# An earlier start of the expert dot products in a hybrid decoder layer, with uneven top-k halves

## The diff under test

The fixed count of 256 steps to a front becomes a table of stage widths for each front (mixer groups, pairs, projection, first half, second half). An offset in the old stages is scaled to the new width. Chunk 0's second half has 56 steps, and the first dot stands at its first step (before: 24 dots, in the last 24 of its 42 steps). Chunk 1's front has 240 steps, those of chunks 2 and 3 have 256; their halves have 34 and 48, or 36 and 48 steps. `PAIRED` goes from 800 to 816, so 16 pairs more are gathered as two short rows. Sizes are also made to follow `CHUNK`, which is 2 tiles everywhere, as before; VectorE waits once more in each scan, on a bank of TensorE's results.

```diff
-STEPS = UNITS * TOPK
-PAIRED = 800
+PAIRED = 816
-EARLY = 24
-PAIRS = NC * STEPS
+CHUNK = (2, 2, 2, 2)
+PAIRS = TILES * TILE
+WIDTHS = ((128, 28, 16, 42, 56), (118, 24, 16, 34, 48)) + ((128, 28, 16, 36, 48),) * 2
+EARLY = 56
+BEGIN = [EARLY + sum(map(sum, WIDTHS[1:c])) - (0 if c else sum(WIDTHS[0])) for c in range(NC)]
+END = EARLY + sum(map(sum, WIDTHS[1:]))
+EDGES = (0, ATC, ATW, ATD, ATD + PD, ATD + 2 * PD)
...
-        def step(c, off):
-            return EARLY + (c - 1) * STEPS + off
+def step(c, off):
+    stage = max(n for n in range(5) if EDGES[n] <= max(off, 0))
+    length = EDGES[stage + 1] - EDGES[stage]
+    return BEGIN[c] + sum(WIDTHS[c][:stage]) + (off - EDGES[stage]) * WIDTHS[c][stage] // length
...
 def share_of_pe(p):
-    at, off = divmod(p - EARLY, STEPS)
-    if at == NC - 1:
+    if p >= END:
         return 0.6
+    c, off = position(p)
     if off < ATC:
-        return 0.4 if off % PA >= 19 else 0.0
+        return SHARES[c][0] if off % PA >= 19 else 0.0
     if off < ATW:
         return 0.0
     if off < ATD:
-        return 0.4
-    return 0.75 if off < ATD + 30 else 1.0
+        return SHARES[c][1]
+    return SHARES[c][2] if off < ATD + 30 else SHARES[c][3]
+
+SHARES = ((0.0, 0.0, 0.0, 1.0),) + ((0.4, 0.4, 0.75, 1.0),) * 3
...
+                if s == 1:
+                    emptied(dve, c, j * MA + 10)
                 dve.tensor_tensor(y, yt1[:, :], zs[:, t, gg * GW:(gg + 1) * GW], ALU.mult)
...
-                o = step(c, ATD)
+                o = place(c, ATD)
                 if c + 1 < NC:
-                    weave(o + 5, front_dt(c + 1), 5)
-                until(o + 5)
-                weave(o + PD, front_d(c, 0), 40)
-                weave(o + 2 * PD, front_d(c, 1), 40)
+                    weave(o(5), front_dt(c + 1), 5)
+                until(o(5))
+                weave(o(PD), front_d(c, 0), 18 * CHUNK[c] + 4)
+                weave(o(2 * PD), front_d(c, 1), 18 * CHUNK[c] + 4)
```

More of the change, by code:

```diff
@@ L18 @@
 NT = T // P
-NC = SEQ // T
+CHUNK = (2, 2, 2, 2)
+NC = len(CHUNK)
+TILES = SEQ // P
+FIRST = [sum(CHUNK[:c]) for c in range(NC + 1)]
 WINDOWS = (2, 4, 8, 16)
@@ L63, with position @@
 ATD = ATW + PW
+EDGES = (0, ATC, ATW, ATD, ATD + PD, ATD + 2 * PD)
[3 more added lines that the diff above has]
+    return BEGIN[c] + sum(WIDTHS[c][:stage]) + (off - EDGES[stage]) * WIDTHS[c][stage] // length
+def position(p):
+    c = max(c for c in range(NC) if BEGIN[c] <= p)
+    at = p - BEGIN[c]
+    for stage, width in enumerate(WIDTHS[c]):
+        if at < width:
+            return c, EDGES[stage] + at * (EDGES[stage + 1] - EDGES[stage]) // width
+        at -= width
 def step_of_v(q):
@@ L70, in step_of_v, with made_main, made_turn, ordinals @@
     return min(q + LEAD, PAIRED)
+DECAYS = (7, 8, 10, 11)
+CONV = (0, 1, 3, 4)
+def made_main(c, m):
+    if CHUNK[c] == NT:
+        return True
+    if m < AJ * MA:
+        return m % MA not in DECAYS[2:]
+    return not AJ * MA + MC + 2 <= m < AJ * MA + MC + 4
+def made_turn(c, m):
+    if m < AJ * TA:
+        return not (c == 0 and m % TA in CONV or CHUNK[c] < NT and m % TA in (6, 9))
+    return CHUNK[c] == NT or not AJ * TA + 2 <= m < AJ * TA + 4
+def ordinals(made, n):
+    table, total = [], 0
+    for c in range(NC):
+        table.append([])
+        for m in range(n):
+            table[c].append(total)
+            total += made(c, m)
+    return table + [[total]]
+MAIN_AT = ordinals(made_main, AJ * MA + MC + MW + MD)
+TURN_AT = ordinals(made_turn, AJ * TA + TW + TD)
+def where(q):
+    tile = q // TILE
+    c = max(c for c in range(NC) if FIRST[c] <= tile)
+    return c, tile - FIRST[c], q // TOPK - FIRST[c] * PH
 def share_of_pe(p):
-    at, off = divmod(p - EARLY, STEPS)
-    if at == NC - 1:
+    if p >= END:
         return 0.6
+    c, off = position(p)
     if off < ATC:
-        return 0.4 if off % PA >= 19 else 0.0
+        return SHARES[c][0] if off % PA >= 19 else 0.0
     if off < ATW:
@@ L302, in weave, with mains, scans, place @@
                     pass
+        def mains(c, m):
+            return MAIN_AT[c + m // len(MAIN_AT[0])][m % len(MAIN_AT[0])]
         def turns(c, m):
[L307 to L310, removed]
+            return TURN_AT[c + m // len(TURN_AT[0])][m % len(TURN_AT[0])]
+        def scans(c, j, s):
+            return 2 * AJ * FIRST[c] + 2 * CHUNK[c] * j + s
         def emptied(eng, c, m):
-            eng.wait_ge(main_free, c * MAINS + m + BANKS)
+            eng.wait_ge(main_free, mains(c, m) + BANKS)
         def unturned(eng, c, m):
             eng.wait_ge(turn_free, turns(c, m) + BANKS)
-        def step(c, off):
-            return EARLY + (c - 1) * STEPS + off
+        def place(c, x):
+            return lambda off: step(c, x + off)
         def row(table, q):
@@ L424, in _ @@
             for n, (table, q, _, _) in enumerate(ORDER):
-                c, u, k = q // STEPS, q // TOPK % UNITS, q % TOPK
+                (c, _, u), k = where(q), q % TOPK
                 r = n % ROWS
@@ L485, in dt_product @@
                 pe.wait_ge(xt_ready, (c + 1) * 16)
-                pe.wait_ge(st_used, c * 4 * AJ + STATE)
-                for t in range(NT):
+                pe.wait_ge(st_used, scans(c, 0, 0) + STATE)
+                for t in range(CHUNK[c]):
                     for k in range(KD):
@@ L591, in front_a2 @@
                     pe.wait_ge(conv_out, j * 4 + 2)
-                for t in range(NT):
+                for t in range(nt):
                     dst_ = turn_bank(c, j * TA, 5 + t)
@@ L617, in front_a2 @@
                 scan_scores(c, j, 0)
-                for s in range(4):
-                    if s < 3:
+                for s in range(2 * nt):
+                    if s < 2 * nt - 1:
                         scan_scores(c, j, s + 1)
-                    until(o + (22, 25, 28, 30)[s])
+                    until(o((22, 25, 28, 30)[s]))
                     scan_outputs(c, j, s)
@@ L633, in front_a3 @@
                     for ct in range(2):
-                        for t in range(NT):
-                            last = pe.transpose(dst_[:, ct * T + t * P:ct * T + (t + 1) * P],
+                        for t in range(CHUNK[c]):
+                            last = pe.transpose(dst_[:, (ct * CHUNK[c] + t) * P:(ct * CHUNK[c] + t + 1) * P],
                                                 yg[:, t, gg * GW + ct * P:gg * GW + (ct + 1) * P], ident[:, :])
@@ L639, in front_pair @@
             def front_pair(c, q):
-                o = step(c, ATC + q * PC)
-                until(o)
+                o = place(c, ATC + q * PC)
+                until(o(0))
                 w = block_in(c, BA // RING, 3 * q)
                 dst_ = bank(c, AJ * MA, 2 * q)
-                channels(dst_, w, xT).then_inc(block_done, 1)
+                channels(c, dst_, w, xT).then_inc(block_done, 1)
                 if q == 0:
@@ L648, in front_pair @@
                     unturned(pe, c, AJ * TA)
-                until(o + 3)
+                until(o(3))
                 lo, hi = block_in(c, BA // RING, 3 * q + 1), block_in(c, BA // RING, 3 * q + 2)
                 dst_ = bank(c, AJ * MA, 2 * q + 1)
+                tc = CHUNK[c] * P
                 for ct in range(2):
                     for k in range(2 * KD):
-                        last = pe.matmul(dst_[:, ct * T:(ct + 1) * T], (lo, hi)[k // KD][:, k % KD, ct * P:(ct + 1) * P],
-                                         yT[:, k, :], start=(k == 0), stop=(k == 2 * KD - 1))
+                        last = pe.matmul(dst_[:, ct * tc:(ct + 1) * tc], (lo, hi)[k // KD][:, k % KD, ct * P:(ct + 1) * P],
+                                         yT[:, k, 0:tc], start=(k == 0), stop=(k == 2 * KD - 1))
                 last.then_inc(block_done, 2)
             def front_w(c):
-                o = step(c, ATW)
+                o = place(c, ATW)
                 pe.wait_ge(pair_merged, (c + 1) * 4)
-                for t in range(NT):
+                for t in range(CHUNK[c]):
                     for half in range(2):
-                        until(o + 4 * t + 2 * half)
+                        until(o(4 * t + 2 * half))
                         dst_ = bank(c, AJ * MA + MC, 2 * t + half)
@@ L678, in front_w @@
                 h = hb[c % 2]
-                for t in range(NT):
-                    until(o + 10 + 4 * t)
-                    pe.wait_ge(h_ready, c * NT + t + 1)
+                for t in range(CHUNK[c]):
+                    until(o(10 + 4 * t))
+                    pe.wait_ge(h_ready, FIRST[c] + t + 1)
                     for half in range(2):
@@ L881, in until @@
                             diagonal(o + 1 - LEAD2)
-                    for t in range(NC * NT):
+                    for t in range(TILES):
                         if o == step_of_v((t + 1) * TILE - 1) + 4:
@@ L889, in front_a1 @@
             def front_a1(c, j):
-                o = step(c, j * PA)
-                until(o + 2)
```

(135 more changed lines are left out.)

308 lines of the change are left out of this document (164 added, 144 removed).

## The computation

```python
merged = sigmoid(g_pool) * a_out + sigmoid(g_ssm) * m_out
h = layer_norm(alpha * h + merged @ w_out)
# PEER: 8 heads, two sides of 128 keys, 16 experts chosen of 16384
q = (h @ w_q).reshape(t, 8, 2, 128)
s = einsum('thkc,knc->thkn', q, sub_keys)
top_s, top_i = top_k(s, 16)                      # per side
cand_s = top_s[:, :, 0, :, None] + top_s[:, :, 1, None, :]
best_s, best_pos = top_k(cand_s.reshape(t, 8, 256), 16)
expert_idx = ...                                 # row numbers of the chosen experts
gate = softmax(best_s)
d = einsum('td,thkd->thk', h, expert_u[expert_idx])
out = einsum('thk,thkd->td', gelu(d) * gate, expert_v[expert_idx])
h = layer_norm(alpha * h + out)
```

## Where the time went without the edit

| what | us |
|---|---|
| median of 3 runs (lowest, highest) | 3858.7 (3846.63, 3872.18) |
| the profiled execution, its own time | 3858.49 |
| its span in the profile | 3856.5 |
| TensorE matmul busy | 3136.4 |
| VectorE busy | 2944.2 |
| GpSimd busy | 2104.1 |
| ScalarE busy | 942.1 |

### Profiler output for the unedited kernel

One profiled execution on the slowest core, in us unless ns is written; L12 is line 12 of the kernel. 1 busy time (PEld: TensorE's weight loads), 2 busy tenths in 40 slices (PEclk: granted clock), 3 DMA queues, 4 the chain that ended last, 5 costly groups with the idle time before them and its releaser, 6 DMA issues. The chain is left out here.

```text
span 3856.5 us, 40140 instructions
## 1 busy us (share of the span) xinstructions
PE 3136.4 (81%) x12212; PEld 2236.9 (58%) x12212; DVE 2944.2 (76%) x7862; ACT 942.1 (24%) x2241; POOL 2104.1 (55%) x1839
## 2 busy tenths in 40 slices
PE   8999974899997788999998888999887786565655
PEld 7888863677775445777776446777765442121221
DVE  3443289988877899888887898888876997667667
ACT  3332101344411112334412112333411111011111
POOL 0000013776665677666765677766665677555553
PEclk9999986999998999999998899999998898777787
DMA  4233346999999999999999999999999999999997
GB/s 163 99 112 122 147 159 217 386 399 401 402 399 387 337 383 391 383 393 394 406 396 402 340 392 391 399 394 389 390 408 365 336 339 372 423 423 423 423 423 329
DMA packets 306565, 1333.73 MB, mean 346 GB/s; under 512 B 34352, under 2 KB 38832, under 8 KB 249008
## 3 DMA queue, kind: packets, MB, share of 16 engines
q0 software_dynamic: 262656, 1073.86, 71.1%
q1 hardware_dynamic: 42400, 252.61, 16.6%
q10 hardware_dynamic: 1296, 4.72, 0.3%
HBM read 1326.85 MB, written 4.19 MB: 345 GB/s over the span
## 5 line engine op out<-in xcount | busy, mean ns | idle before, releaser
L432 POOL DMA_INDIRECT rowbuf<-eu,idx x800 | 897.7, 1122 | 944.0 <-DVE idx L1373 539.6
L1392 DVE CUSTOM_DVE_ANT_0 rowbuf<-rowbuf,hb 128x1024 f32<-128x1024 f32 x884 | 1078.1, 1221 | 171.7 <-DMA rowbuf<-eu,idx 99.2
L432 POOL DMA_INDIRECT rowbuf<-ev,idx x800 | 920.9, 1151 | 489.4 <-PE vbank L549 224.9
L549 PE MATMUL vbank<-rowbuf,vdiag 128*128 128x512 f32 x1500 | 785.9, 659 | 253.9 <-DMA rowbuf<-ev,idx 164.8
L471 PE MATMUL main<-xT,ring 128*128 128x256 f32 x3584 | 801.4, 384 | 80.0 <-ACT mm L894 67.9
L471 PEld LDWEIGHTS main<-xT,ring 128*128 128x128 f32 x3584 | 691.4, 193 | 182.5 <-issue 86.1
L1417 DVE SCALAR_TENSOR_TENSOR acc<-rowbuf,hact,acc 128x1024 f32<-128x1024 f32 x509 | 654.0, 1285 | 155.6 <-DMA rowbuf<-ev,idx 142.7
L549 PEld LDWEIGHTS vbank<-rowbuf,vdiag 128*128 128x128 f32 x1500 | 290.3, 208 | 673.9 <-issue 461.2
L851 ACT ACTIVATE vdiag<-ident,hact 128x128 f32<-128x128 f32 x457 | 168.9, 395 | 547.3 <-DVE hact L1400 393.1
L654 PE MATMUL main<-late,ring 128*128 128x256 f32 x1024 | 234.8, 392 | 25.3 <-issue 17.2
L654 PEld LDWEIGHTS main<-late,ring 128*128 128x128 f32 x1024 | 200.6, 197 | 58.3 <-issue 20.5
(11 more groups left out here) (223 smaller groups left out, 3366.5 us busy)
## 6 DMA issues: line engine op xcount, KB each, us to landing
ring<-wblocks SPq DMA_DIRECT2D x224, 1024.0 KB, 8.2
rowbuf<-eu,idx POOLq DMA_INDIRECT x800, 9.2
rowbuf<-ev,idx POOLq DMA_INDIRECT x800, 8.9
xT<-xt SPq DMA_DIRECT2D x4, 1024.0 KB, 18.1
pw<-poolw SPq DMA_DIRECT2D x16, 256.0 KB, 9.5
zy<-x SPq DMA_DIRECT2D x4, 1024.0 KB, 13.8
h_out<-acc ACTq DMA_DIRECT2D x8, 512.0 KB, 8.0
craw_ln<-ln1g SPq DMA_DIRECT2D x4, 512.0 KB, 15.9
```

Of the source, the lines that this page charges most:

```text
L432: pool.indirect_dma_start(rows[r], None, (eu, ev)[table], bass.IndirectOffsetOnAxis(ap=idx[c % 2][:, u, k:k + 1], axis=0)).then_inc(row_re ...
L549: last = pe.matmul(vbank[half][:, :], vdiag[:, n % DIAGS, :], r[:, half * 512:(half + 1) * 512], start=first, stop=False, skip_group_check ...
L1392: last = dve.tensor_tensor_reduce(r, r, hb[c % 2][:, t, :], 1.0, 0.0, ALU.mult, ALU.add, hdot[:, g % 2, k:k + 1])
```

## Measured

The kernel now needs 1.5% more time.

The change made the kernel slower: 3920.9 us (3913.71 to 3929.06) against 3862.2 us of the kernel before in the same runs, a ratio of 1.0154 with a 95% interval of 1.0135 to 1.0173. The profiled execution took 3921.69 us, its span is 3919.6 us against 3856.5, so 63 us are to be found.

What follows compares the result with a forecast made beforehand. VectorE was taken to bound chunk 0's second half, the DMA engines everything after. Saving 80 us of transfers for 56 us of growth nets 24 us, less 4 us for side costs: 3839 us, range 3813 to 3868.

Steps and rivals of the forecast that it cites:

- the sum: Whole kernel: 80 us of later DMA time saved, less 56 us of growth in chunk 0's second half, less 4 us.
- "The DMA engines are the bound": From front 1 to the tail, DMA share 0.93 to 1.00, so 31.5 MB fetched earlier save 80 us at 394 GB/s.
- "busy only 28 of 96 us": Chunk 0's second half: TensorE has room to sum nearly all of some 28 second-table rows; four left to VectorE cost 5 us.
- The stage grows by some 56 us: Chunk 0's second half: 32 more dots about 42 us, four rows on VectorE about 5, first gather's landing 9.2.
- "4 us off": Deduction for chunk 0's second half perhaps reaching the DMA limit, 16 pairs going to short rows (2 us), and unbalanced halves.
- The part of the 80 us that lay in the tail: Tail, DMA share 0.98: its portion of the 80 us saved by transfers taken out later; no separate size was given.
- The strongest way to no gain: Dots crowd chunk 0's second half to 170 us and 48-step halves run some 5 us over in three fronts: 3872 us.

## Afterwards

### Why the prediction was wrong

It forecast 3839 us, faster by about 20 us, and the kernel took 3920.9 us, 1.5% slower. In what follows a step is one dot; a chunk's front is its mixer groups, pairs, projection and two top-k halves, front 1 that of the second of the four chunks; the tail is what is left after the last front.

The main cause: the dots were moved into and out of stages that were bound by other engines than the DMA engines, by which the sum counted. The 32 dots more in chunk 0's second half cost their time at once (chunk 0 ended 50 us later), and only the 16 steps that left the tail paid back (46 us). The 16 that left front 1 paid nothing: TensorE paced its first stage, with more to do there than before, and that front grew by 19 us. And the shift put the end of a tile into the second half of each front, which VectorE bounds; fronts 2 and 3 took 19 and 21 us more. 50 + 19 + 19 + 21 - 46 = 63 us, the difference of the two spans.

- "The DMA engines are the bound" from front 1 on, so that 31.5 MB moved earlier save 80 us at 394 GB/s: this is the step that failed. It was read from a DMA share of 1.00. But TensorE was close behind, busy 0.91 of the time in front 1's mixer groups and 0.94 in front 2's, and it set the pace once bytes had left. With the early start alone, 32 steps fewer in front 1, that front took 835 us instead of 838, and the kernel 3900.0 us against 3858.6; the front's first stage fell to a DMA share of 0.91 and still lasted 426 us. With half of TensorE's projection products in front 1 left out as well, that stage took 383 us and the kernel 3864.6 (beside 3860.7 of the kernel before). Nor did all the bytes leave: 32 steps are 33.6 MB, and front 1 moved 299.6 MB instead of 322.8, with 4 MB of weights among them that the kernel before had loaded in chunk 0. In the whole change front 1 moved only 4 MB less for its 16 steps (16.8 MB). The Trainium skill (Perfetto Trace Analysis, Identifying the Most-Contended Engine) calls occupancy misleading for DMA, since there are 16 engines. The traces here agree: in the kernel after, a share of 0.97 stands beside 364 GB/s in one stage and beside 402 GB/s in another.
- TensorE "busy only 28 of 96 us" in chunk 0's second half, so that summing rows there is free: wrong. Those 28 us were front 1's own projections and convolutions, done ahead of their steps. With rows to sum in front of them in its program, TensorE did none of them early and spent 95 us waiting for rows; front 1's mixer groups then had 405 us of TensorE work instead of 378, and took 434 us for 118 steps where 128 had taken 413. That this lead is worth some 20 us is read from the traces: in the kernel before, fronts 2 and 3 had next to no lead and took 440 and 436 us for the same 128 steps. No run put it back by itself.
- The stage grows by some 56 us: somewhat high. It took 143 us for 96, 47 more, and front 1 began 50 us later. 31 more dots and 4 sums took their 1.2 and 1.3 us each, and the waits for gathers 5 us, not 9.
- "4 us off" for the uneven halves and the rest: more than ten times too small, since the halves took 13, 19 and 20 us more in the three fronts. The second half is bound by VectorE (111 of 119 us before, and hardly a wait), and 6 more dots were not all that came: the end of a tile (seven rows summed on VectorE, the tile's norm, the start of the next), 15.5 us of VectorE work, had stood just behind the stage, in mixer groups where VectorE has room (374 of 440 us), and the shift of the fronts' first steps from 24 to 56 (and by 16 from front 2 on) moved it in. The sum left it out. With even halves but the shifted steps the kernel took 3922.9 us, no better than the whole change. With the early start and the shift undone and the uneven halves kept, it took 3884.5 us against 3858.6, so the widths alone cost 26 us. In the halves of fronts 2 and 3 the tile's end alone added 16 to 19 us, the widths alone 6 to 11, both together 19 to 20.
- The part of the 80 us that lay in the tail came: 16 steps fewer, 46 us less; a step of the tail takes 594 / 216 = 2.75 us.
- The strongest way to no gain was named as a crowded stage of 170 us and 48-step halves some 5 us over in each front. The stage lasted 143 us; the halves ran over by 13 to 20 us; that front 1 would give nothing back was not among the ways named. Slower by over 1%, which is what came, had been given 0.08.

### What to carry to other kernels

Before work is moved into an idle stretch, look at what that stretch does already, since an engine that waits little may be running ahead for the next stage, and work put in front of that in its program takes the lead away. Credit a transfer that is taken out of a stage only after the busy shares of the other engines in that same stage have been read: where one of them is nearly as busy as the DMA engines (TensorE 0.91 to 0.94 here), saved bytes may be worth little. When a schedule is shifted, follow every piece that is tied to the count (here the end of each tile) and see into which stage it falls.

### What the runs showed of the hardware

A DMA share near 1.00 told little of the rate: in the kernel after, three stages with a share of 0.97 moved 364, 375 and 402 GB/s. In front 1's mixer groups, which TensorE paced, 104 steps took 426 us and 118 took 434: 0.6 us a step, where a step in the tail takes 2.75.
